# Layer 1's branch and output products as three fp32r passes, with low halves made behind MLA's value copies

**Profiler page.** How to read it: one execution, slowest core, us unless ns; L and a number is a source line. 1 busy time by engine, 2 the same in 40 slices (tenths; PEclk the granted TensorE clock), 3 DMA queues, 4 the chain that set the end, 5 groups by cost and what they waited for, 6 DMA issues and landing times.

```text
span 3163.2 us, 41782 instructions
## 1 busy us (share of the span) xinstructions
PE 2963.8 (94%) x16861; PEld 2341.7 (74%) x16861; DVE 1753.5 (55%) x2957; ACT 1206.2 (38%) x1973; POOL 275.3 (9%) x148
## 2 busy tenths in 40 slices
PE   7999899999889699999999999999998999999998
PEld 3666554445667488876688866889997998897997
DVE  4148867753334567733457862269653554545554
ACT  2033421144343533333133133267546444434444
POOL 2000000000000000000000000000030342320442
PEclk8999999999999899999999999999999999989999
DMA  7223324423334123231222432345552554422662
GB/s 240 80 67 94 94 67 138 129 83 110 117 107 161 66 81 106 82 101 59 91 69 67 149 108 80 107 159 184 178 177 77 149 168 141 141 94 77 173 180 87
DMA packets 419618, 366.64 MB, mean 116 GB/s; under 512 B 20261, under 2 KB 392582, under 8 KB 419172
## 3 DMA queue, kind: packets, MB, share of 16 engines
q1 hardware_dynamic: 416928, 359.11, 36.6%
q0 software_dynamic: 1472, 4.47, 0.4%
q10 hardware_dynamic: 1028, 0.39, 0.1%
HBM read 360.80 MB, written 3.15 MB: 115 GB/s over the span
## 4 chain that ended last, share of the span: by engine, by line
PE 77%; DVE 11%; ACT 5%; issue 5%; DMA 2%; POOL 0%; SPq 0%; POOLq 0%; DVEq 0%; ACTq 0%
PE banks L1128 9%; PE banks L875 7%; PE banks L968 6%; PE banks L1000 6%; PE banks L1002 5%; PE banks L1001 5%; PE banks L991 3%; PE banks L1390 3%; DVE conv_out L2642 3%; PE banks L887 2%; PE banks L1381 2%; PE banks L889 2%; PE banks L888 2%; ACT narrow_hi L1640 1%; PE banks L1091 1%
## 5 line engine op out<-in xcount | busy, mean ns | idle before, releaser
L2432 DVE TENSOR_TENSOR narrow_lo<-wring,narrow_hi 128x1024 fp32r<-128x1024 f32 (+1 forms) x212 | 268.9, 1270 | 378.1 <-ACT narrow_hi L1640 377.9
L1000 PE MATMUL banks<-operand_narrow,narrow_hi 128*128 128x256 f32 x1312 | 388.7, 296 | 24.3 <-POOL narrow_lo L845 9.4
L1640 ACT ACTIVATE narrow_hi<-wring 128x1024 fp32r<-128x1024 f32 (+2 forms) x312 | 309.0, 998 | 226.0 <-PE banks L1002 141.2
L845 POOL TENSOR_TENSOR narrow_lo<-wring,narrow_hi 128x1024 fp32r<-128x1024 f32 x100 | 251.3, 2516 | 1427.3 <-ACT narrow_hi L1640 1427.3
L1001 PE MATMUL banks<-operand_narrow,narrow_hi 128*128 128x256 f32 x1312 | 372.5, 284 | 0.0
L1002 PE MATMUL banks<-operand_narrow,narrow_lo 128*128 128x256 f32 x1312 | 372.5, 284 | 0.0
L2642 DVE SCALAR_TENSOR_TENSOR conv_out<-conv_in,vectors,conv_out 128x512 f32<-128x512 f32 (+1 forms) x464 | 286.7, 618 | 15.3
L1000 PEld LDWEIGHTS banks<-operand_narrow,narrow_hi 128*128 128x128 f32 x1312 | 252.7, 193 | 37.6 <-POOL narrow_lo L845 13.0
L1001 PEld LDWEIGHTS banks<-operand_narrow,narrow_hi 128*128 128x128 f32 x1312 | 252.9, 193 | 1.9 <-issue 0.2
L1002 PEld LDWEIGHTS banks<-operand_narrow,narrow_lo 128*128 128x128 f32 x1312 | 252.8, 193 | 0.0
L1381 PE MATMUL banks<-operand_a,wring 128*128 128x512 f32 (+1 forms) x512 | 172.9, 491 | 6.1 <-DVE conv_in L2660 6.1
(11 more groups left out here) (431 smaller groups left out, 6125.8 us busy)
## 6 DMA issues: line engine op xcount, KB each, us to landing
wring<-in_w_in_dram SPq DMA_DIRECT2D x52, 1024.0 KB, 5.3
wring<-in_w_ada_dram SPq DMA_DIRECT2D x48, 1024.0 KB, 5.6
wring<-in_ffn_wup_dram SPq DMA_DIRECT2D x44, 1024.0 KB, 5.1
wring<-in_w_ff_in_dram SPq DMA_DIRECT2D x32, 1024.0 KB, 5.5
wring<-in_w_ff_out_dram SPq DMA_DIRECT2D x32, 1024.0 KB, 5.6
wring<-in_ffn_wdown_dram SPq DMA_DIRECT2D x32, 704.0 KB, 4.4
wring<-in_w_in_dram SPq DMA_DIRECT2D x36, 512.0 KB, 4.9
wring<-in_w_in_dil_dram SPq DMA_DIRECT2D x18, 1024.0 KB, 5.0
```

What stands on the lines that cost most here:

```text
L845: pool.tensor_tensor(NL[:, v % 4, 0:kn, :], w, NH[:, v % 4, 0:kn, :].bitcast(F32), ALU.subtract).then_inc(ev("narrow_lo_pool"), 1)
L1000: pe.matmul(out, wh, a[:, 0:SEQ], start=first, stop=False)
L1640: act.activation(dst, src, f, **kw).then_inc(*inc)
L2432: tt(NL[:, v % 4, 0:kn, :], w, NH[:, v % 4, 0:kn, :].bitcast(F32), ALU.subtract).then_inc(ev("narrow_lo"), 1)
```

**Starting point.**

| what | value |
|---|---|
| time, median of 3 runs | 3163.86 us (3161.44 to 3164.73) |
| the profiled execution: own time, span | 3165.07 us, 3163.2 us |
| mean granted TensorE clock | 0.974 |
| TensorE busy | 2963.8 us (94%) |
| VectorE busy | 1753.5 us (55%) |
| ScalarE busy | 1206.2 us (38%) |
| GpSimd busy | 275.3 us (9%) |
| chain that ended last | PE 77%, DVE 11%, ACT 5%, issue 5%, DMA 2% |
| VectorE, low half of one 128x1024 weight tile | 1270 ns mean |

**Task.**

```python
def _merge_branches(pt, ys, p):
    g_a, g_b, g_c = jnp.split(jax.nn.sigmoid(pt[10]), 3, axis=-1)
    return (g_a * ys[0] + g_b * ys[1] + g_c * ys[2]) @ p['w_out']
...
def _token_mixer(h, hc, p, cos, sin, last):
    parts = _split_cols(h @ p['w_in'] + p['b_in'])
    ...
    y_b, yc_b = _mla_mixer(parts, cparts, p, cos, sin, last)      # ... @ p['mla_wo']
    y = _merge_branches(parts, (y_a, y_b, _conv_module(parts[9], p)), p)   # ... @ p['conv_wo']
```

**Change tried.** Layer 1's `co`, `mo` and `wout` products run in three fp32r passes of 256 columns through the same generator as layer 0's. The halves of their operands lie in columns 256 to 511 (high) and 0 to 255 (low) of tiles whose upper columns layer 1 does not use. The weight halves get their own slots (`unit_slot`), two alternating pairs. In both layers VectorE makes at most the low halves of a pair's surplus fillers ahead of the value copies, and the rest behind them. Layer 0's second feed-forward weight gets its low half one step earlier (`lows(n_low[0] + m // 7)`), and `first_tiles` runs its keep-clock matmuls before it waits for weights.

```diff
     def unit_slot(u):
+        if u >= late:
+            v = u - late
+            return 3 + v if v < 2 else 6 + v % 2 if v < 32 else 9 + v % 2
...
+    def mix_halves(l, m):
+        return (AN[:, m, SEQ:512], AN[:, m, 0:SEQ]) if l else (MXH[:, m, :], MXL[:, m, :])
+    def conv_halves(l, m):
+        return (COL[:, m, SEQ:512], COL[:, m, 0:SEQ]) if l else (COH[:, conv_tile(m), :], COL[:, m, :])
+    def mla_halves(l, h):
+        return (COH[:, h, SEQ:512], COH[:, h, 0:SEQ]) if l else (MOH[:, h, :], MOL[:, h, :])
+    def out_halves(l, m):
+        return (GLO[:, m, SEQ:512], GLO[:, m, 0:SEQ]) if l else (AH[:, m, :], GLO[:, m, :])
...
-                    split=lambda i: name in ("co0", "mo0"),
+                    split=lambda i: name[:2] != "wo",
...
-        cols_phase(f"wout{l}", W["w_out"][l], 0, D, l == 0)
+        cols_phase(f"wout{l}", W["w_out"][l], 0, D)
...
         def first_tiles(n, ready, *names, idle=0):
             tiles = []
+            start_tile(F[names[0][0]])
+            keep_clock(F[names[0][0]], idle)
...
-            keep_clock(tiles[0][0], idle)
             for k in range(KD):
...
-            run(branch("co1", CV, n, None, (0,)) if l else conv_split((0,)))
+            run(conv_split(l, (0,)))
...
-            if l:
-                todo = {"co": branch("co1", CV, n, lambda k: pe.wait_ge(ev("conv_ready"), KD + k + 1), range(1, KD)),
-                        "mo": branch("mo1", B, n, None, (0, 2, 4, 6))}
...
+            todo = {"co": conv_split(l, range(1, KD)), "mo": mla_split(l, (0, 2, 4, 6))}
...
-                run(branch("mo1", B, n, lambda k: None, (1, 3, 5, 7)))
-                cols("wout1", KD, G, n, lambda k: pe.wait_ge(ev("merged_out"), KD * 3 + k + 1))
...
+            run(mla_split(l, (1, 3, 5, 7)))
...
+            for m in range(KD):
+                product3(F[f"wout{l}"] + m, l, out_halves,
+                         None if m else lambda k: pe.wait_ge(ev("out_lo"), KD * l + k + 1))
...
+            if l:
+                act.wait_ge(*done(F["kr1"]))
+                for m in range(KD):
+                    op(mix_halves(l, m)[0], AF[:, m, 0:n], ACT.Copy, (ev("mix_hi"), 1))
+            split(n_split[0])
+            split(n_split[0])
             root(TD[:, 0, 0:n])
...
+            for m in range(KD):
+                hi, lo = mix_halves(l, m)
+                dve.wait_ge(ev("mix_hi"), KD * l + m + 1)
+                tt(lo, AF[:, m, 0:n], hi.bitcast(F32), ALU.subtract).then_inc(ev("mix_lo"), 1)
+            lows(n_low[0] + 1)
             ts(KR[:, :], bank(t), vec(f"bkr{l}"), None, ALU.add).then_inc(*free(t))
...
-                for name, q in fillers[u // 2]:
+                for left, (name, q) in zip(range(len(fillers[u // 2]), 0, -1), fillers[u // 2]):
                     filler(name, q)
-                if l == 0 and u >= 22 and u % 4 == 2:
-                    mla_low((u - 22) // 2)
-                    mla_low((u - 22) // 2 + 1)
+                    if left > 2:
+                        lows(n_low[0])
                 value(u)
                 value(u + 1)
+                lows(n_low[0] + min(len(fillers[u // 2]), 2) - 1)
+                heads = (u - n_units + 10) // 2
+                if heads >= 0 and u % 4 == 2:
+                    mla_low(heads)
+                    mla_low(heads + 1)
...
-                if l == 0 and m:
-                    lows(n_low[0])
+                if 0 < m < KD - 1 or l == 0 and m:
+                    lows(n_low[0] + m // 7)
...
                     else:
-                        lows(n_low[0])
                         lows(n_low[0])
```

More of the change, by code:

```diff
@@ L345, in unit_slot @@
     def unit_slot(u):
-        branch, mix_out, up = (pl.unit_at[pl.first[name]] for name in ("co0.1", "wout0", "up0"))
+        branch, mix_out, up, late = (pl.unit_at[pl.first[name]] for name in ("co0.1", "wout0", "up0", "co1.0"))
+        if u >= late:
+            v = u - late
+            return 3 + v if v < 2 else 6 + v % 2 if v < 32 else 9 + v % 2
         if u < branch:
@@ L876, in parts, with product3 @@
             mm.then_inc(*made(t))
-        def product3(t, hi, lo, ready=None):
+        def product3(t, l, halves, ready=None):
             u = pl.unit_at[t]
@@ L883, in product3 @@
             wh, wl = unit_parts(u)
+            out = bank(t, 0, toks(l))
             for k in range(KD):
@@ L886, in product3 @@
                     ready(k)
-                pe.matmul(bank(t), wh[:, k, :], hi(k), start=k == 0, stop=False)
-                pe.matmul(bank(t), wh[:, k, :], lo(k), start=False, stop=False)
-                mm = pe.matmul(bank(t), wl[:, k, :], hi(k), start=False, stop=k == KD - 1)
+                hi, lo = halves(l, k)
+                pe.matmul(out, wh[:, k, :], hi, start=k == 0, stop=False)
+                pe.matmul(out, wh[:, k, :], lo, start=False, stop=False)
+                mm = pe.matmul(out, wl[:, k, :], hi, start=False, stop=k == KD - 1)
@@ L890, in product3, with branch_split @@
             mm.then_inc(*made(t))
-        def branch_split(name, hi, lo, ready, halves):
-            for half in halves:
+        def branch_split(name, l, halves, event, chosen):
+            for half in chosen:
                 for j in range(2):
-                    t = F[f"{name}.{half}"] + j
+                    t = F[f"{name}{l}.{half}"] + j
                     if half % 2:
-                        product3(t, hi, lo, ready if half == 1 and j == 0 else None)
-                    else:
-                        product3(t, lambda k: MXH[:, k, :], lambda k: MXL[:, k, :],
-                                 (lambda k: pe.wait_ge(ev("mix_lo"), k + 1)) if name == "co0" and half + j == 0 else None)
-                    if name != "co0" or half:
+                        product3(t, l, halves,
+                                 (lambda k: pe.wait_ge(ev(event), KD * l + k + 1)) if half == 1 and j == 0 else None)
+                    else:
+                        product3(t, l, mix_halves, (lambda k: pe.wait_ge(ev("mix_lo"), KD * l + k + 1))
+                                 if name == "co" and half + j == 0 else None)
+                    if l == 0 and (name != "co" or half):
@@ L903, in branch_split, with conv_split @@
                         ada_slot()
                     yield
[L906 to L912, removed]
+        def conv_split(l, chosen):
+            return branch_split("co", l, conv_halves, "conv_lo", chosen)
@@ L914, in cols_a, with mla_split @@
+        def mla_split(l, chosen):
+            return branch_split("mo", l, mla_halves, "mla_lo", chosen)
         def cols_a(name, n, skip=0):
@@ L1452, in _ @@
             fillers = mla_fillers(l)
-            if l:
-                todo = {"co": branch("co1", CV, n, lambda k: pe.wait_ge(ev("conv_ready"), KD + k + 1), range(1, KD)),
-                        "mo": branch("mo1", B, n, None, (0, 2, 4, 6))}
-            else:
-                todo = {"co": conv_split(range(1, KD)), "mo": mla_split((0, 2, 4, 6))}
+            todo = {"co": conv_split(l, range(1, KD)), "mo": mla_split(l, (0, 2, 4, 6))}
             for pair, _ in enumerate(mla(l)):
@@ L1464, in _ @@
                 pe.wait_ge(*freed(F[f"m{l}.v{u}"]))
-            if l:
-                run(branch("mo1", B, n, lambda k: None, (1, 3, 5, 7)))
-                cols("wout1", KD, G, n, lambda k: pe.wait_ge(ev("merged_out"), KD * 3 + k + 1))
-            else:
-                run(mla_split((1, 3, 5, 7)))
+            run(mla_split(l, (1, 3, 5, 7)))
+            if l == 0:
                 pe.wait_ge(*freed(F["adat1.11"]))
-                for m in range(KD):
-                    product3(F["wout0"] + m, lambda k: AH[:, k, :], lambda k: GLO[:, k, :],
-                             None if m else lambda k: pe.wait_ge(ev("out_lo"), k + 1))
+            for m in range(KD):
+                product3(F[f"wout{l}"] + m, l, out_halves,
+                         None if m else lambda k: pe.wait_ge(ev("out_lo"), KD * l + k + 1))
             moments(F[f"ln1_{l}"], n)
@@ L2001, in _ @@
             co = gates(f"co{l}", l, 2 * KD, n)
-            if l == 0:
-                split(0)
-                split(1)
+            if l:
[4 more added lines that the diff above has]
+            split(n_split[0])
             root(TD[:, 0, 0:n])
@@ L2017, in conv_high @@
             def conv_high(m):
-                act.wait_ge(ev("conv_ready"), m + 1)
-                op(COH[:, conv_tile(m), :], CV[:, m, :], ACT.Copy, (ev("conv_hi"), 1))
+                act.wait_ge(ev("conv_ready"), KD * l + m + 1)
+                op(conv_halves(l, m)[0], CV[:, m, 0:n], ACT.Copy, (ev("conv_hi"), 1))
             for i in range(12):
@@ L2035, in _ @@
                 op(dst, bank(t), ACT.Copy, free(t))
-                if l == 0 and 4 <= i < 10:
+                if 4 <= i < 10:
                     conv_high(i - 4)
[L2038 to L2042, removed]
+                if 10 <= i < 12:
+                    split(n_split[0])
+            conv_high(6)
+            conv_high(7)
```

(81 more changed lines are left out.)

**Estimate beforehand.** TensorE was taken to set the pace almost everywhere, so each stretch was priced by its waits. Layer 0's attention 17, its feed-forward 14, layer 1's start 5 and layer 1 otherwise 0 summed to 36 us: 3164 to 3128 us, range 3110 to 3146.

**After the run.** The edit saved 1.5% of the run time.

The changed kernel takes 3117.28 us, median of 4 runs (3112.17 to 3118.66), against 3164.15 us of the kernel before in the same comparison: a ratio of 0.9851 (95% interval 0.9834 to 0.9868), about 47 us less. The profiled execution's span fell from 3163.2 to 3115.9 us, 47.3 us.

What follows compares the result with a forecast made beforehand.

Steps and rivals of the forecast that it cites:

- Copying MLA's values out before the weight subtractions gives 17 us in layer 0: Layer 0's attention: values copied first come at once, so TensorE's transposes lose most of 21.3 us of waits; 17 us gained.
- At layer 0's feed-forward the earlier low half and the moved keep-clock matmuls give 14 us: Layer 0's feed-forward: weights made earlier, tiles follow the operands and end near 1100 instead of 1115.5; 14 us gained.
- the stalls I had allowed for behind them: Layer 0's feed-forward: some stalls expected behind the first two tiles, allowed for in counting 14 us.
- At layer 1's start the moved matmuls give 5 us: Layer 1's start: keep-clock matmuls of 6.92 us run during a DMA wait of 5.22 us instead of after it; 5 us gained.
- 22 three-pass tiles woven into layer 1's MLA give 11 us, 13.6 less what late low halves cost: Layer 1's attention: a tile takes 2.86 us instead of 3.48; 13.6 us over 22 tiles, of which 11 kept.
- The discount: Layer 1's attention: 13.6 us cut to 11, since every third tile's low half arrives barely in time.
- VectorE's eight operand and two weight subtractions cost 6 us ahead of layer 1's MLA: Before layer 1's branches: subtractions of 0.42 and 1.27 us delay the operation the query path hangs on; about 6 us lost.
- The last 16 tiles give nothing, and 4 to 5 us go at MLA's last halves and at the end: Layer 1's end: copy, subtraction and double buffering last a tile, no gain; attention's last halves cost 3 us, end 1 to 2.
- The way to a slower kernel: the later low halves starve TensorE, 1 us at each of some 60 tiles: Both layers: waits for late low halves eat the 36 us and leave layer 1's extra work; about 3185 us, slower 0.04.

**Why the prediction was right, and where its sizes were off.**

The main cause: TensorE waited for small VectorE operations that stood in the wrong place of VectorE's program, 21.3 us in layer 0's attention and 23.1 us ahead of its feed-forward. Putting those operations elsewhere accounts for 34 of the 47 us, and moving keep-clock matmuls (products whose result is not used, run only to keep TensorE's clock up) into a wait for a DMA at layer 1's start for 6. The fp32r passes themselves bring about 7: with layer 1's products left as plain fp32 the kernel still took 3123.43 us, ratio 0.9878, 38.6 us less than the kernel before. A low half below is what VectorE computes by subtracting a weight's or an operand's fp32r copy from it.

- *Copying MLA's values out before the weight subtractions gives 17 us in layer 0.* Right. With this reordering alone the kernel took 3144.19 us, ratio 0.9944 (0.9927 to 0.9960), 17.8 us less; TensorE's waits for the copies fell from 21.3 to 2.6 us. Of the reason one part was too narrow: I let the subtractions wait for ScalarE's copies and these for earlier tiles. In the longest wait of the kernel before (3.52 us, to 946.07) ScalarE's copy itself had waited 1.83 us for the DMA of a weight chunk, and VectorE took two more subtractions ahead of the values. Whatever is late, a subtraction that must wait holds the copies behind it in program order:

```profile
942.13 1.06 ACT L1640 ACTIVATE branch_w_hi<-wring 128x1024 fp32r<-128x1024 f32 x1 [1.83 <-DMA wring<-in_w_in_dram]
943.29 1.23 DVE L2443 TENSOR_TENSOR branch_w_lo<-wring,branch_w_hi 128x1024 fp32r<-128x1024 f32 x1 [6.09 <-ACT branch_w_hi L1640]
944.43 1.29 DVE L2836 TENSOR_TENSOR mla_out_lo<-mla_qn,mla_out_hi 128x512 fp32r<-128x512 f32 x2
945.63 0.48 DVE L2832 COPY mla_qn<-banks 128x128 f32<-128x128 f32 x2
...
946.07 1.07 PE L1159 MATMUL banks<-consts,probs 128*128 128x128 f32 x8 [3.52 <-DVE mla_qn L2832]
```

- *At layer 0's feed-forward the earlier low half and the moved keep-clock matmuls give 14 us.* Right, 16.5 us by the traces: the tiles follow the operands, and the stalls I had allowed for behind them did not come. But the credit was laid on the wrong half. The step was named after the moved matmuls; with the matmuls put back behind the weights the tiles lose nothing, and with the second weight's low half put back into the normalization TensorE waits 17.57 us and the kernel takes 3126.47 us, 9 to 12 us more than the changed kernel.
- *At layer 1's start the moved matmuls give 5 us.* Right, 6.3 us: with them put back, TensorE waits 5.99 us for the DMA and then spends 6.96 us on them.
- *22 three-pass tiles woven into layer 1's MLA give 11 us, 13.6 less what late low halves cost.* Right in size: 10.2 us between MLA's value projections and its last value product. The discount is explained only in part, since the waits for low halves there came to 1.7 us.
- *VectorE's eight operand and two weight subtractions cost 6 us ahead of layer 1's MLA.* Right, 6.9 us: they took 2.75 and 2.27 us on the chain that ended last, and ScalarE's copies of the operand, which no term of the sum held, stand there with 1.23 us more.
- *The last 16 tiles give nothing, and 4 to 5 us go at MLA's last halves and at the end.* This is the step that failed, by size: the stretch from MLA's last value product to the last output pass took 52.76 instead of 56.10 us, 3.3 us less where I had some 4 to 5 us more. I had let a weight's copy, its subtraction and the change of its two slots take as long as a plain tile (3.48 us); copy and subtraction take 1.06 and 1.23 us and mostly fit under a tile of 2.9 us, and TensorE waited only 5.3 us in all for halves of weights and operands.
- *The way to a slower kernel: the later low halves starve TensorE, 1 us at each of some 60 tiles.* It did not come. In the changed kernel TensorE's waits for the low halves of these products' weights are 14.1 us in both layers, of which 1.8 us were there before. (Its 3185 us is also 3 us short of its own terms, 3164 - 36 + 60.)

The 8 us at the last 16 tiles and the 4.6 us by which the places before layer 1 were put too low, less 1.7 us at the two other terms of layer 1, make the 11 us between the forecast of 3128 us and the measured 3117 us.

The clock shows in the kernel with the second feed-forward weight's low half made late. Its stretches are the keep-clock matmuls, the wait, the first passes and the rest of the first tiles (us; busy time and instructions of TensorE, its loads, VectorE, ScalarE, GpSimd; granted clock, DMA share, GB/s):

```profile
1054.00:1062.70 8.70, 8.70 (x16) 3.19 (x16) 7.38 (x12) 5.13 (x8) 0.00 (x0) 0.80 0.00 0
1062.70:1080.20 17.50, 0.00 (x0) 0.00 (x0) 12.60 (x19) 17.04 (x29) 0.00 (x0) 0.65 0.00 0
1080.20:1082.00 1.80, 1.74 (x4) 1.48 (x5) 1.62 (x4) 0.48 (x1) 0.00 (x0) 0.50 0.39 81
1082.00:1094.00 12.00, 12.00 (x47) 9.52 (x47) 0.11 (x1) 0.74 (x2) 0.00 (x0) 0.87 0.22 77
```

After the keep-clock matmuls TensorE did nothing for 17.5 us, and the tiles began at 0.50 of the clock, the 1.2 GHz level: passes started 0.43 us apart, and 0.23 us apart from 1085.1 on. So the matmuls did not keep the clock up over the wait. The Trainium skill says in "TensorE: Matmul & The Clock Gate", section "What's actually happening", that "the default state is throttled, and activity releases the throttle"; the rows agree. In the changed kernel the same matmuls are followed by tiles that run in short bursts as operands come; from the first burst on passes start 0.23 us apart within a burst, and the granted clock from 1052 to 1081.3 us is 0.94.

Standing right ahead of the tiles, behind the wait, the matmuls cost more than they give. With the low-half order of layer 0's attention changed alone they ran there from 1079.29 to 1086.74 us, 7.45 us, and the 48 passes behind them took 11.4 us to the start of the last; with the matmuls ahead of a wait of 17.57 us, in the kernel of the rows above, the passes took 13.2 us. So 7.45 us bought 1.8. No run here leaves the matmuls out altogether.

**What to carry to other kernels.**

Where an engine runs in program order, put the operation that frees another engine ahead of one that may itself have to wait: here that order alone, without a single operation less, was worth 17.8 us. Before giving a product fewer passes, look at what TensorE waits for: three waits of the kernel before came to 50 us (21.3, 23.1 and 5.2), and the passes brought 7. Matmuls that keep the clock up belong into a wait that is there anyway; behind it they cost 7.45 us here for a gain of 1.8.

**What was not expected of the hardware.**

A plain fp32 tile of 256 columns took 3.48 us for eight matmuls (27.86 us for eight tiles), 0.435 us each; an fp32r pass of the same columns took 0.123 us of TensorE's busy time in the stretch behind layer 1's MLA (47.41 us for 384), and 0.119 us in a stretch of the kernel before (40 us for 336). So three passes cost 0.82 to 0.85 of the plain matmul, and the plain matmul costs 3.5 to 3.7 passes. The Trainium skill counts four passes for true fp32 ("FP8 and Floating Point Precision", section "TensorE Precision Notes"); the rows here come out below that.
